# Branch weights by plain loads, no barriers between stages, and feed-forward groups from the last, in an eight-core encoder block

## The chip, the cores and the metric

One Trainium2 chip, all eight cores. Each core computes one of the eight batch elements by itself; the cores share the memory and nothing else. The metric is device microseconds of the slowest core, one launch, and of several launches the median.

## The reference, cut to what matters

Per batch element `x` is 4096 x 1024, float32.

```python
mod = silu(c) @ w_ada + b_ada                       # 6 x 1024: shift, scale, gate, twice
h = modulate(rmsnorm(x, norm1_g), sh1, sc1)
z = h @ w_in                                        # 1024 x 8208
qk, v_a, o_a, u_b, v_b, mg_pre, if_pre = split(z)
# branch A: conv over positions and silu on q, k; four heads of 256; matrix-memory recurrence
# in chunks, once forward and once backward over the sequence, the two summed
y_a = headnorm(mlstm_fwd(q, k, v) + mlstm_bwd(q, k, v)) * sigmoid(o_a)
# branch B: spatial gating in 128-position chunks
y_b = gelu(u_b) * (w_s @ layernorm(gelu(v_b)) + b_s)
mix = sigmoid(mg_a) * y_a + sigmoid(mg_b) * y_b
x = x + g1 * (mix @ w_out)
h2 = modulate(rmsnorm(x, norm2_g), sh2, sc2)
x = x + g2 * (square(relu(h2 @ w1)) @ w2)           # 1024 x 4096, 4096 x 1024
out = rmsnorm(x, normf_g)
```

## The kernel before, in words

All operations are recorded first (`SCH.op`, line 59) with the engine, the buffers read and written, and a cost. `Sched.schedule` (137) then simulates the engines with these costs and writes down one order per engine, inside each segment taking, of the ready operations, the one recorded first. Waits become semaphores. `barrier` (134) closes a segment: at its end SP waits for the last operation of every engine and for the last transfer of every semaphore, and every other engine waits for SP. Transfers are issued by SP (plain, one queue, in order) or by POOL (a second queue; these may change the type on the way, and it is how weights become bf16). SBUF is one arena that each segment lays out anew, so a segment's buffers can be loaded only behind the barrier.

Segment one, start and projection loop (417 to 632). Eight 1 MiB loads of `w_ada` give the first shift and scale. `p2_weight_loads` has POOL load six groups of 512 columns of `w_in` as bf16 into `wsgu`, the last two over bytes that held `w_ada`. The loop runs over 32 tiles of 128 positions. `norm1_a/b/t` make the tile's normalized transpose in `hT` (ACT, POOL, TensorE, ACT), `p2_proj` its six products of eight 512-column matmuls, banks 0 to 5; gelu and tanh empty them, `bn_stats` and `bn_aggr` (line 614) and DVE make the layernorm, 8 small matmuls the position mixing, and one store writes the 256 KB of the branch to `mix_d` from the single buffer `mxb`. TensorE's order per tile: gates of tile i, six groups of tile i+1, every third tile a modulation part (`mod_part`, 2 MiB of `w_ada` behind it), transposes of tile i+2, mixing of tile i. From tile 8 on `cast_weights` lets POOL copy one 256-column piece of `w_in` per tile to bf16 in DRAM (`wq_d`, `wg_d`, 20 pieces of 0.5 MB).

Segment two makes the gate sums (a chain of ACT, TensorE and DVE on bank 1). Segment three is the heads (line 910): `prep_part` makes q, k, v of one of 8 blocks of 512 positions per head, and `chunk_pair` does one forward chunk of head hF beside one backward chunk of head hF-1, so the first pass over the 32 chunks is forward only and the fifth backward only, from the last position down. Forward results go to `hf_d` (two buffers `hfo`) and are read back (three buffers `hfi`) by the backward chunk, whose result goes to `mixa_d`. Ten slots keep q, k, v for the backward pass. From block 6 on one POOL copy per block makes bf16 of `w_out`, `w1`, `w2` in DRAM (18 of 1 MB).

Segment four is the feed-forward: SP loads the 16 MB of `w1` and `w2`, `w_out` and the gains, and 16 groups of 256 positions follow, first to last. `load_group` loads and adds the two branches, `mix_out` and `resid` project and normalize them (bank 2), `ffn1` makes 128 hidden columns (banks 0, 1, 3) and `ffn2` adds them into banks 4 to 7. The next group's preparation is woven into the 32 steps of the current one.

Of the kernel before, what the change touches and what calls it, by code (L numbers as in the profile page):

```python
# [12 lines left out]
D = 1024  # L13
# [29 lines left out]
class Sched:  # L43
    def __init__(self):
        self.all = []
        self.res = {}
        self.seg = 0
        self.by_rank = set()
        self.lead = 0
        self.consts = []  # L50
# [72 lines left out]
    def alias(self, old, new):  # L123
# [13 lines left out]
    def schedule(self):  # L137
# [6 lines left out]
        for si, ops in enumerate(segs):  # L144
# [15 lines left out]
            left = len(ops)  # L160
            while left:
# [16 lines left out]
                o.fin = st + o.lat  # L178
                seg_order[e].append(o)
# [60 lines left out]
def build_program(debug=False, stop_after=99):  # L240
# [41 lines left out]
    with es:  # L282
# [12 lines left out]
        def alloc(shape, dt=F32):  # L295
# [3 lines left out]
            nb = n * (4 if dt == F32 else 2)  # L299
            nb = (nb + 31) // 32 * 32  # L300
            off = ptr[0]
            ptr[0] += nb
            assert (ptr[0] <= top[0] or off >= top[0]) and ptr[0] <= ARENA_WORDS * 4, ("arena overflow", ptr[0], top[0])
# [6 lines left out]
            return ap  # L310

        top = [ARENA_WORDS * 4]

        def alloc_top(shape, dt=F32):
            n = 1
            for s_ in shape[1:]:
                n *= s_
            nb = (n * (4 if dt == F32 else 2) + 31) // 32 * 32
            top[0] -= nb
            save = ptr[0]  # L320
            ptr[0] = top[0]
            ap = alloc(shape, dt)
            ptr[0] = save
# [17 lines left out]
        def DMA(q, o_ap, i_ap, reads, writes, sem, **kw):  # L341
            if q == "pool":
# [3 lines left out]
                          reads, writes, dsem=sem, occ=0.4 if q == "sp" else 1.5, lat=3.0 + nbytes / (200e3 if q == 'sp' else 120e3))  # L346
# [53 lines left out]
        n2gs = alloc([128, 8])  # L400
        base_ffn = ptr[0]
        cm = alloc([128, 640])
# [5 lines left out]
        cB = alloc([128, 8])  # L408
        bifs = alloc([128, 512])
        cws = alloc([128, 48])  # L410
        cbs = alloc([128, 16])
        bss = alloc([128, 8])
        for n, (dst, src) in enumerate([(ident, identb), (cm, cmask), (cB, c_b), (bifs, bifb), (cws, cwp), (cbs, cbp),
                           (bss, bsp), (n2gs, n2gp)]):
            SCH.consts.append(R("const", n))
            DMA("sp", dst, src, [], [R("const", n)], new_dsem())
# [778 lines left out]
```

How the kernel before makes its waits and increments, by code:

```python
    def replay(e, h):  # L1112
        for o in order[e]:
            for d in o.waits:
                if d.dsem is not None:
                    h.wait_ge(d.dsem.handle, d.dval)
                else:
                    h.wait_ge(esem[d.eng], d.count)
            if o.fn is None:
                if o.signal:
                    h.nop().then_inc(esem[e], 1)
                continue
            ins = o.fn(h)
            if o.dsem is not None:
                ins.then_inc(o.dsem.handle, 16)
            elif o.signal:
                ins.then_inc(esem[e], 1)
```

## Time and profile before

| | us |
|---|---|
| three runs | 2630.06, 2648.0, 2733.32; median 2648.0 |
| profiled execution | 2636.7 |
| its span on the slowest core (core 2) | 2635.1 |
| spans of the eight cores | 2600.2 to 2635.1 |
| busy: TensorE matmul, DVE, ACT, POOL | 2207.7, 1381.5, 1116.8, 907.5 |

The profile is that of one execution; its own time is the span of the slowest core and 1.6 us around it. Busy time is an average over stages; a stage's limit is read from windows of that stage and from what ended the waits in it. L345, L352, L372, L387 and L392 are the helpers that record transfers, matmuls, activations and two kinds of DVE or POOL operations, so such a line stands for many places of the kernel.

### The profile page before, as it was taken

To read this page: it belongs to the slowest core of one execution; us is meant where nothing else is said; L and a number is where in the kernel's file an instruction comes from. 1 tells how busy PE (TensorE), PEld (TensorE's weight loads), DVE (VectorE), ACT (ScalarE), POOL (GpSimd) and SP (SyncE) were. 2 spreads that over 40 slices of the span, in tenths; PEclk is the share of its full clock that TensorE was granted. 3 is DMA by queue.
4 is the path that set the end of the run, shared out by engine and by line. 5 is a ranking of instruction groups with operands and counts; after the bars stand their busy time and mean duration, and the time that the engine had idled before them with its cause. 6 is when DMAs were issued, how large, how long until landed. Compare 5 with 4: busy or idle time off the path is not lost.

```text
span 2635.1 us, 48575 instructions; the slowest of 8 cores (2600.2 to 2635.1 us)
## 1 busy us (share of the span) xinstructions
PE 2207.7 (84%) x14758; PEld 1336.7 (51%) x15024; DVE 1381.5 (52%) x3047; ACT 1116.8 (42%) x2252; POOL 907.5 (34%) x1087
## 2 busy tenths in 40 slices
PE   1198895685987999999997508999999999999997
PEld 0044442342554555555553205666666666666665
DVE  0166664564776887888787603333333333333432
ACT  0154442342665676676674402333333333333332
POOL 0155553441101665665566501222222222222222
PEclk9999998897999999999998858999999999999999
DMA  8728696631015455553122390111111111111110
GB/s 183 115 97 124 128 142 100 117 40 64 17 31 112 103 106 127 108 130 85 52 65 79 93 327 25 49 49 49 49 49 49 49 49 49 49 49 49 45 33 33
DMA packets 144073, 215.46 MB, mean 82 GB/s; under 512 B 14852, under 2 KB 101444, under 8 KB 139464
## 3 DMA queue, kind: packets, MB, share of 16 engines
q1 hardware_dynamic: 100968, 176.39, 21.1%
q0 software_dynamic: 42848, 35.95, 13.5%
q8 instruction: 124, 2.03, 0.3%
q14 instruction: 133, 1.09, 0.1%
HBM read 197.90 MB, written 79.71 MB: 105 GB/s over the span
## 4 chain that ended last, share of the span: by engine, by line
PE 68%; DMA 8%; DVE 7%; issue 6%; SPq 3%; ACT 3%; POOL 2%; another core or an unknown queue 2%; DVEq 0%; ACTq 0%; POOLq 0%
PE ps L352 67%; DVE arena L392 5%; SPq L345 3%; ACT arena L372 3%; DMA mix_d<-arena 3%; DMA arena<-b_ada 2%; DMA mod_d<-arena 2%; PE ps L364 1%; POOL arena L387 1%; DVE arena L387 1%; DMA arena<-mixa_d 1%; DVE arena L384 0%; DVE arena L886 0%; DMA hf_d<-arena 0%
## 5 line engine op out<-in xcount | busy, mean ns | idle before, releaser
L352 PE MATMUL ps<-arena 128*128 128x512 bf16 (+6 forms) x13734 | 2160.2, 320 | 338.2 <-DVE arena L387 92.0
L352 PEld LDWEIGHTS ps<-arena 128*128 128x128 bf16 (+1 forms) x14000 | 1272.1, 98 | 1181.0 <-issue 423.3
L387 POOL TENSOR_TENSOR arena<-arena 128x1 f32<-128x1 f32 (+3 forms) x654 | 707.9, 1089 | 1315.7 <-DVE arena L387 437.0
L392 DVE SCALAR_TENSOR_TENSOR arena<-ps,arena 128x256 bf16<-128x256 f32 (+6 forms) x1474 | 606.3, 414 | 664.3 <-ACT arena L372 519.7
L372 ACT ACTIVATE arena<-ps 128x256 f32<-128x256 f32 (+2 forms) x966 | 493.7, 524 | 1006.6 <-PE ps L352 741.7
L372 ACT ACTIVATE arena<-arena 128x256 bf16<-128x256 f32 (+5 forms) x546 | 394.4, 728 | 296.0 <-POOL arena L387 118.2
L392 DVE SCALAR_TENSOR_TENSOR arena<-arena 128x256 bf16<-128x256 f32 (+2 forms) x257 | 269.8, 1050 | 147.5 <-DMA mix_d<-arena 75.1
L372 ACT ACTIVATE arena<-ps,arena 128x256 bf16<-128x256 f32 (+3 forms) x512 | 254.7, 520 | 119.2 <-DVE arena L387 30.1
L387 DVE TENSOR_TENSOR arena<-ps,arena 128x512 bf16<-128x512 f32 (+4 forms) x294 | 168.9, 582 | 125.6 <-PE ps L352 114.0
L384 POOL TENSOR_SCALAR arena<-arena 128x1 f32<-128x1 f32 (+2 forms) x317 | 151.0, 479 | 151.2 <-ACT arena L372 116.6
L392 DVE SCALAR_TENSOR_TENSOR arena<-arena,ps 128x514 f32<-128x514 f32 x240 | 178.7, 745 | 32.5 <-PE ps L352 25.9
L364 PE MATMUL ps<-arena 128*128 128x128 bf16 x1024 | 80.6, 223 | 74.2 <-DVE arena L387 59.7
L364 PEld LDWEIGHTS ps<-arena 128*128 128x128 bf16 x1024 | 68.2, 99 | 102.0 <-issue 79.8
L387 DVE TENSOR_TENSOR arena<-arena 128x2 f32<-128x2 f32 (+2 forms) x162 | 51.7, 320 | 67.0 <-DMA arena<-mixa_d 57.0
L383 DVE TENSOR_SCALAR arena<-arena 128x1 f32<-128x1 f32 (+3 forms) x68 | 29.8, 440 | 76.7 <-DMA arena<-wsT 44.7
L599 DVE BATCH_NORM_STATS2 arena<-arena 128x6 f32<-128x512 f32 x64 | 41.7, 680 | 52.8 <-ACT arena L372 52.8
L776 POOL CAST arena<-arena 128x4 bf16<-128x4 f32 x64 | 13.7, 220 | 153.1 <-DVE arena L387 119.6
L384 DVE TENSOR_SCALAR arena<-arena 128x1 f32<-128x1 f32 (+1 forms) x128 | 33.9, 265 | 56.1 <-ACT arena L372 55.9
L372 ACT ACT_TABLE_LOAD x4 | 5.1, 1283 | 90.8 <-PE ps L352 51.5
L372 ACT ACTIVATION_READ_ACCUMULATOR arena<-arena 128x1 f32 x224 | 42.8, 191 | 0.0
L384 DVE TENSOR_SCALAR arena<-ps,arena 128x128 bf16<-128x128 bf16 x128 | 37.5, 334 | 7.8 <-ACT arena L372 5.8
L886 DVE RECIPROCAL arena<-arena 128x2 f32<-128x2 f32 (+1 forms) x160 | 26.1, 163 | 13.6 <-DVE arena L392 0.8
(15 smaller groups left out, 57.8 us busy)
## 6 DMA issues: line engine op xcount, KB each, us to landing
arena<-x SPq DMA_DIRECT2D x64, 512.0 KB, 4.8
arena<-w_ada SPq DMA_DIRECT2D x8, 2048.0 KB, 12.1
hf_d<-arena SPq DMA_DIRECT2D x128, 128.0 KB, 2.4
arena<-hf_d SPq DMA_DIRECT2D x128, 128.0 KB, 2.3
w_d<-w POOLq DMA_DIRECT2D x16, 1024.0 KB, 9.4
arena<-w_d SPq DMA_DIRECT2D x16, 1024.0 KB, 26.2
out<-arena SPq DMA_DIRECT2D x32, 512.0 KB, 3.2
arena<-w_ada SPq DMA_DIRECT2D x8, 1024.0 KB, 35.7
```

The costliest lines, as they stand in the source:

```text
L345: return SCH.op(q, lambda e, o_ap=o_ap, i_ap=i_ap, kw=kw: e.dma_start(out=o_ap, in_=i_ap, **kw), reads, writes, dsem=sem, occ=0.4 if q == ...
L352: ins = e.matmul(o_, l_, r_, start=st, stop=sp)
L364: ins = e.transpose(o_, i_, ident)
L372: return SCH.op("act", lambda e, o_=o_, i_=i_, func=func, kw=kw: e.activation(o_, i_, func, **kw), reads, writes, occ=t)
L383: return E(eng, lambda e, o_=o_, i_=i_: e.tensor_scalar(o_, i_, s1, None, op0), reads, writes, t)
L384: return E(eng, lambda e, o_=o_, i_=i_: e.tensor_scalar(o_, i_, s1, s2, op0, op1), reads, writes, t)
L387: return E(eng, lambda e, o_=o_, a_=a_, b_=b_, op=op: e.tensor_tensor(o_, a_, b_, op), reads, writes, 0.6 if op == ALU.pow else vcost(eng, ...
L392: e.scalar_tensor_tensor(o_, a_, sc, b_, op0, op1), reads, writes, vcost("dve", o_))
L599: E("dve", lambda e, o_=st2[:, sb + hh * 6:sb + hh * 6 + 6], i_=gv[k][:, cs]: e.bn_stats(o_, i_), [R("gv", k, hh)], [R("st2", i % 4, hh)], ...
L776: E("pool", lambda e, o_=vS[nm][k_][:, :, 256], i_=gsc["u" + nm][:, c0:c0 + 13:4]: e.tensor_copy(o_, i_), [RGS], [R("v", nm, k_, 0), R("v" ...
L886: E("dve", lambda e, o_=rd, i_=dn: e.reciprocal(o_, i_), [RSM], [RSM], 0.2)
```

## The change

- The six projection groups are loaded by SP as float32 into parts of the later `hT` and a staging area (`hst`), and cast to bf16 by ACT and DVE, four pieces each (`cast_group`). `w_ada` is loaded first, constants in the order of need.
- All barriers go; there is one segment. `alloc` takes the owners of a buffer and, where a buffer covers bytes of an older one, makes its first write wait for the operations on exactly those (`alias`). `hT` is laid out by blocks of 512 positions, so that it comes free block by block.
- In the simulation, transfers of one queue now follow one another.
- Three of the 20 casting copies stay in the loop (tiles 20 to 22); 17 go to the heads' blocks 1 to 9, two per block, and the feed-forward's start at block 10 instead of 6.
- The loop's store leaves from `vn` (two buffers), `b_ada` and `mod_d` have four semaphores each, and the transposes of tile i+2 stand before the last two groups of tile i+1.
- The feed-forward's buffers are placed where bytes come free first (`place`), its groups run from the last to the first, `h2t` also receives the second branch, and the first four `ffn1` use only banks 0 and 1. ACT's square of the heads writes into `mxo` instead of a buffer of its own.

```diff
-            assert r.lw is None and not r.rd, key
-            r.rd = list(prev)
+            assert r.lw is None, key
+            r.rd = list({o.gid: o for o in r.rd + prev}.values())
...
+                if o.dsem is not None:
+                    qfree[e] = max(qfree[e], st + 1.0) + o.lat - 3.0
+                    o.fin = max(o.fin, qfree[e] + 2.0)
...
+            for r in regions:
+                if r[0] < off + nb and off < r[1]:
+                    assert r[2] and keys, ("no owner", shape, r)
+                    old += r[2]
+            regions.append((off, off + nb, keys))
+            if old:
+                SCH.alias(old, keys)
...
-                DMA("pool", wsgu[g], w_in[:, c0:c0 + 512].rearrange("(kc p) n -> p kc n", p=128),
-                    [R("wad", 4)] if n == 0 else [], [R("wsgu", g)], None)
...
+            DMA("sp", hst[b].rearrange("p (k n) -> p k n", k=8), w_in[:, c0:c0 + 512].rearrange("(kc p) n -> p kc n", p=128),
+                [], [R("stg", b)], stg_sem[b])
...
+                if q % 2:
+                    ACTF(o_, i_, AF.Copy, [R("stg", b)], [R("wsgu", g, q)])
+                else:
+                    E("dve", lambda e, o_=o_, i_=i_: e.tensor_copy(o_, i_), [R("stg", b)], [R("wsgu", g, q)], 0.75)
...
-                cast_weights(i + 3)
+                if 20 <= i < 23:
+                    cast_piece("q", 0, i - 20, [R("ss", i)])
...
             if i + 1 < NT:
-                p2_proj(i + 1)
+                p2_proj(i + 1, (2, 3, 0, 1))
+            if i + 2 < NT:
+                norm1_t(i + 2)
+            if i + 1 < NT:
+                p2_proj(i + 1, (4, 5))
...
-            STT(mxb[k], sg[k], 1.0, gu[k], ALU.add, ALU.mult, ryb + rsg, [R("mxb")])
-            DMA("sp", mix_d[i * 128:(i + 1) * 128, :], mxb[k], [R("mxb")], [RM(i)], mxb_sem[k])
-        SCH.barrier()
+            STT(vn[k], sg[k], 1.0, gu[k], ALU.add, ALU.mult, ryb + rsg, [R("vn", k)])
+            DMA("sp", mix_d[i * 128:(i + 1) * 128, :], vn[k], [R("vn", k)], [RM(i)], mxb_sem[k])
...
-        SCH.barrier()
...
-                ACTF(junk3, hs[k2], AF.Square, [R("hs", k2)], [R("junk3"), RS2], accum_out=sml[:, so + 4:so + 5])
+                ACTF(mxo[k2], hs[k2], AF.Square, [R("hs", k2)], [R("mxo", k2), RS2], accum_out=sml[:, so + 4:so + 5])
...
-                if nxt >= 6 and nxt < 6 + len(casts):
-                    dst, src, rr = casts[nxt - 6]
-                    DMA("pool", dst, src, [R("P", "F", (nxt % 8) % 2)], [rr], None)
-        SCH.barrier()
...
+                pace = [R("P", "F", (nxt % 8) % 2)]
+                for kind, h_, j_ in pieces[2 * nxt - 2:2 * nxt]:
+                    cast_piece(kind, h_, j_, pace)
+                if nxt == 5:
+                    load_og(0)
+                if nxt >= 10 and nxt < 10 + len(casts):
+                    dst, src, rr = casts[nxt - 10]
+                    DMA("pool", dst, src, pace, [rr], None)
...
+            for o_ in range(base_ffn // 32, len(when) - nu + 1):
+                m = max(when[o_:o_ + nu])
+                if m < 99 and (best is None or m < best[0]):
+                    best = (m, o_)
...
-                DMA("sp", mai, mixa_d[ts_, :], [R("mixa_d", i, hh_) for hh_ in range(4)], [R("mai")], mai_sem)
+                DMA("sp", h2t, mixa_d[ts_, :], [R("mixa_d", i, hh_) for hh_ in range(4)], [R("h2t")], mai_sem)
...
+        order_g = list(range(NG - 1, -1, -1))
...
-            c3 = (g * 32 + ft) % 3
-            bk = (0, 1, 3)[c3]
+            c3 = fctr[0] % 3
+            bk = (0, 1, 3)[c3] if fctr[0] >= 4 else fctr[0] % 2
+            fctr[0] += 1
...
-        for g in range(NG):
-            steps = p4_steps(g + 1) if g + 1 < NG else {}
+        for n, g in enumerate(order_g):
+            nx = order_g[n + 1] if n + 1 < NG else None
+            steps = p4_steps(nx) if nx is not None else {}
```

## Rows read from the trace of the kernel before

**Rows 1.** The page's first part: busy us, share of the span, instructions of each engine.
```profile
PE 2207.7 (84%) x14758; PEld 1336.7 (51%) x15024; DVE 1381.5 (52%) x3047; ACT 1116.8 (42%) x2252; POOL 907.5 (34%) x1087
```

**Rows 2.** Windows: us; busy PE, PEld, DVE, ACT, POOL; clock, DMA share, GB/s.
```profile
0.00:131.00 131.00, 19.35 (x80) 3.33 (x80) 9.43 (x13) 9.34 (x13) 15.45 (x18) 1.00 0.83 149
...
156.00:624.00 468.00, 375.50 (x2624) 188.68 (x2664) 286.62 (x539) 189.15 (x293) 224.73 (x134) 0.93 0.61 100
624.00:659.00 35.00, 7.60 (x37) 4.25 (x39) 9.04 (x23) 6.45 (x14) 0.38 (x2) 0.61 0.26 98
...
1393.00:1501.00 108.00, 83.15 (x409) 38.37 (x414) 82.95 (x229) 57.08 (x132) 72.79 (x133) 0.94 0.22 63
1501.00:1599.00 98.00, 14.10 (x64) 6.36 (x66) 9.80 (x22) 7.34 (x14) 6.09 (x4) 0.57 0.76 255
1599.00:2619.00 1020.00, 1013.07 (x6968) 675.20 (x7101) 388.86 (x870) 344.81 (x812) 207.44 (x135) 1.00 0.14 45
```

**Rows 3.** Order of time, TensorE, start of the projections: start, us, instruction [idle before].
```profile
131.65 2.90 PE L352 MATMUL ps<-arena 128*128 128x512 bf16 x7 [41.62 <-DMA arena<-w_in]
...
155.94 4.27 PE L352 MATMUL ps<-arena 128*128 128x512 bf16 x22 [1.08 <-ACT arena L372]
```

**Rows 4.** Windows of all cores, feed-forward weight load: core 2, then core 3.
```profile
1520.00:1540.00 20.00, 0.00 (x0) 0.00 (x0) 0.17 (x1) 0.00 (x0) 0.00 (x0) 0.50 0.96 277
...
1520.00:1540.00 20.00, 8.16 (x24) 2.84 (x24) 1.38 (x2) 1.02 (x1) 0.00 (x0) 0.51 0.99 359
```

**Rows 5.** Order of time, ACT: one pass of 1,024 columns, f32 to bf16.
```profile
155.69 1.06 ACT L372 ACTIVATE arena<-arena 128x1024 bf16<-128x1024 f32 x1
```

**Rows 6.** Order of time, DVE, line 614: one aggregate per tile.
```profile
162.51 0.21 DVE L614 BATCH_NORM_AGGREGATE arena<-arena 128x2 f32<-128x12 f32 x1
...
270.01 0.21 DVE L614 BATCH_NORM_AGGREGATE arena<-arena 128x2 f32<-128x12 f32 x1
...
308.82 0.21 DVE L614 BATCH_NORM_AGGREGATE arena<-arena 128x2 f32<-128x12 f32 x1
...
557.10 0.21 DVE L614 BATCH_NORM_AGGREGATE arena<-arena 128x2 f32<-128x12 f32 x1
...
619.32 0.21 DVE L614 BATCH_NORM_AGGREGATE arena<-arena 128x2 f32<-128x12 f32 x1
```

**Rows 7.** Waits of the projection loop: waiter, awaited, total us, times, longest.
```profile
DVE arena L392 <- DMA mix_d<-arena: 75.1, 9, 25.9
```

**Rows 8.** Stores of mix_d, issue to landing: before, then during the casting copies.
```profile
DMA to landing us min/median/max: 2.0/2.0/2.2
...
DMA to landing us min/median/max: 2.4/10.5/24.0
```

**Rows 9.** DMA queues from 210 to 400 us: packets, MB, share of 16 engines.
```profile
q0 software_dynamic: 12911, 6.51, 55.1%
```

**Rows 10.** Order of time between loop and heads, DVE, ACT and TensorE.
```profile
629.70 0.17 DVE L387 TENSOR_TENSOR arena<-ps,arena 128x16 f32<-128x16 f32 x1
...
639.78 1.28 ACT L372 ACT_TABLE_LOAD   x1 [15.46 <-SPq L1121]
...
647.71 0.36 DVE L383 TENSOR_SCALAR arena<-arena 128x128 f32<-128x128 f32 x2 [1.30 <-ACT arena L372]
...
658.74 6.48 PE L352 MATMUL ps<-arena 128*128 128x512 bf16 x36 [2.12 <-ACT arena L372]
```

**Rows 11.** Stores of hf_d: 690 to 780 us; then landing with casts, 870 to 1000.
```profile
L345 SPq DMA_DIRECT2D hf_d<-arena x21: 319/320/320, 690.6 to 775.5; - x21
...
DMA to landing us min/median/max: 1.7/1.7/2.4
...
DMA to landing us min/median/max: 1.9/4.0/7.7
```

**Rows 12.** Order of time, TensorE: the first second products of the feed-forward.
```profile
1603.63 8.63 PE L352 MATMUL ps<-arena 128*128 128x512 bf16 x58
```

**Rows 13.** Order of time, SP's queue, after the last head.
```profile
1510.57 15.55 SPq L345 DMA_DIRECT2D arena<-w_d  x7
```

More of the change, by code:

```diff
@@ new lines, in build_program @@
+        st2 = alloc([128, 4 * 16], F32, [(nm, m) for nm in ("mv", "ve2", "rs2") for m in range(4)]
+                    + [("st2", m, hh) for m in range(4) for hh in range(2)])
+        wg = alloc([128, 8, 16], BF16, ["wg"])
+        cact = alloc([128, 8], F32, ["cact"])
+        bh = alloc([128, 8], F32, ["bh"])
+        G = alloc([128, 32, 16], F32, ["gates"])
+        base_a = ptr[0]
+        row = alloc([128, 512], F32, [("row", j) for j in range(4)])
+        bada = alloc([128, 512], F32, [("bada", j) for j in range(4)])
@@ L476, in build_program @@
+        for j in range(4):
+            DMA("sp", bada[32 * j:32 * j + 1, :], b_ada[0:1, j * 512:(j + 1) * 512], [], [R("bada", j)], new_dsem())
+        load_x(0)
+        DMA("sp", n1s, n1gb, [], [R("lgs")], new_dsem())
+        load_const(2)
+        ACTF(cact, cB, AF.Silu, [R("const", 0)], [R("cact")])
         for kc in range(8):
@@ L550, in build_program @@
         wst_sem = new_dsem()
-        b2sem = new_dsem()
-        rowsem = new_dsem()
+        b2sem = [new_dsem() for _ in range(4)]
+        rowsem = [new_dsem() for _ in range(4)]
         def mod_load(n):
@@ new lines, in build_program, with freed @@
+                if nxt == 5:
[3 more added lines that the diff above has]
+                    DMA("pool", dst, src, pace, [rr], None)
+        when = [9] * (ARENA_WORDS // 8)
+        def freed(keys, t):
+            for r in regions:
+                if r[2] and all(k in keys for k in r[2]):
+                    for u in range(r[0] // 32, r[1] // 32):
+                        when[u] = t
+        now = {("wqkv",), ("halo", 0)} | {("kT", k, j) for k in range(2) for j in range(2)} | {("acc", k) for k in range(3)}
@@ new lines, in build_program @@
+        now |= {("v", "F", k, j) for k in range(2) for j in range(2)} | {("P", "F", k) for k in range(2)}
+        now |= {("Chat", "F"), ("Cbf", "F", 0), ("Cbf", "F", 1), ("hfo", 0), ("hfo", 1)} | {("halo", c_) for c_ in range(4)}
+        for s_ in range(NS):
+            now |= {("q", s_, 0), ("q", s_, 1), ("kt", s_), ("v", "B", s_, 0), ("v", "B", s_, 1), ("P", "B", s_)}
+        freed(now, 0)
+        for k in range(8):
+            s_ = slot_of[(3, 7 - k)]
+            freed({("q", s_, 0), ("q", s_, 1), ("kt", s_), ("v", "B", s_, 0), ("v", "B", s_, 1), ("P", "B", s_)}, k + 1)
+            freed({("hT", 4 * (7 - k) + j) for j in range(4)}, k + 1)
@@ new lines, in build_program, with place @@
+        for u in range(base_ffn // 32):
+            when[u] = 99
+        def place(shape, dt, res):
+            n = 1
+            for q in shape[1:]:
+                n *= q
+            nu = (n * (4 if dt == F32 else 2) + 31) // 32
+            best = None
+            for o_ in range(base_ffn // 32, len(when) - nu + 1):
+                m = max(when[o_:o_ + nu])
+                if m < 99 and (best is None or m < best[0]):
+                    best = (m, o_)
+            assert best is not None, ("no room", shape)
+            for u in range(best[1], best[1] + nu):
+                when[u] = 99
+            return alloc(shape, dt, res, at=best[1] * 32)
```

509 lines of the change are left out of this document (262 added, 247 removed).

## The prediction

> **What bounds the kernel now.** I read the shares of busy time first, then a table of windows by stage, then the matrix engine's own order of time inside the weak stages. TensorE is busy 84% of the span [rows 1], but the average hides five stages with different limits [rows 2]. From 1599 to 2619 us the feed-forward runs with TensorE busy 1013 of 1020 us at granted clock 1.00: no edit of this change alters its instruction counts, so nothing is to be had there. The loss lies elsewhere. For 131 us TensorE does next to nothing while DMA is 0.83 busy. In the projection loop (156 to 624) it is busy 375 of 468 us at a granted clock of 0.93, with DMA 0.61 busy. Between loop and heads (624 to 659) it works 7.6 of 35 us, and after the last head (1501 to 1599) 14.1 of 98 us while 255 GB/s of feed-forward weights arrive. The reader is to see in [rows 2] that three of these four holes are waits for bytes behind a barrier or a queue, not for an engine.
>
> **Term 1, the start.** Now the six branch weights come as casting loads on POOL's queue; the first projection begins at 131.65, released by w_in, and the third tile at 155.94 [rows 3]. The change loads them as f32 on SP into the later hT area and casts them on ACT and DVE. SP must then deliver, before the sixth group is whole: 8 MiB of w_ada (8.39 MB), six groups of 2 MiB (12.58 MB), three x tiles (1.57), the gains and LayerNorm rows (1.57) and constants (0.7), 24.8 MB. What a core gets from plain loads while all eight load is seen at 1520 to 1540: 277 GB/s on core 2, 359 on core 3 [rows 4]. I take 320, so 78 us, and 4 us for issue and landing, about twice what small transfers take [rows 8, 11]: 82. The last cast (two copies of 1,024 columns on each of two engines, 1.06 us for such a pass on ACT [rows 5]) and its product add about 4, tile 1 another 11, so the third tile starts near 98 instead of 155.9: 57 us less. At 359 GB/s it is 66 less, at 277 it is 46 less; if the 149 GB/s of today's first 131 us [rows 2] is all there is, 166 us of transfer make it 26 more. The casts themselves cost some 13 us on ACT, hidden because ACT is busy 9.3 of the 131 us [rows 2]; without that cover they would cost those 13. SP gets new waits, each reload of a staging half on the products or casts that read it; behind it stand x loads 1 to 3, which are small and wanted later.
>
> **Term 2, the projection loop.** The tiles can be counted by the variance aggregate (line 614), one per tile: 162.51 for tile 2, 619.32 for tile 31, 456.8 us for 29 tiles. Undisturbed stretches are shorter: 270.01 to 308.82 is three tiles with one modulation part among them, 38.8 us; the last five tiles, without modulation, take 62.2 [rows 6]. Eight such triples and five tiles make 372.7, so 84 us are stall. The list of waits names nearly all of it: DVE waits 75.1 us in nine pieces for the store of mix_d [rows 7], which landed in 2.0 us before the casting copies began and in 10.5 (median) to 24.0 us while they ran [rows 8]. Those copies took 55.1% of the 16 engines over 190 us for 6.51 MB [rows 9], 16 us per MB, 8.4 us for a piece of 0.52 MB. The change leaves 3 of the 20 pieces here, gives b_ada and mod_d four semaphores each so that SP no longer waits for one load before issuing the next, and lets the store leave from two vn buffers in turn instead of one. What stays is eight 2 MiB loads of w_ada in the store's queue: I leave 15 of the 84 us. The transposes of tile i+2 move ahead of the last two projection groups; today TensorE idles 1.08 us per tile for their copy [rows 3], 31 us over 29 tiles, of which I take 11, since DVE (287 busy of 468) and POOL chains are close behind. Sum 84 - 15 + 11 = 80 less; bounds 42 (half the stall stays) and 115 (all stall and all idle go).
>
> **Term 3, loop to heads.** Two barriers, the gate arithmetic and the load of the first head's weights stand in line: the gates' last column is ready at 629.70, but their chain runs only from 639.78 to 648.07, and the heads' products from 658.74 [rows 10]. Without barriers the head weights are there before (their three casts are issued at tiles 20 to 22), the chain of 8.3 us can start at 630 and ends at 638. The first convolution product needs none of it; the second uses bank 1, which the gate sums hold until then. So the stream resumes near 639 instead of 659: 20 less (10 if the slots wait for the loop's last buffers, 28 if the products fill the gate chain).
>
> **Term 4, what the heads take over.** The other 17 pieces go into blocks 1 to 9, two per block: 17 x 8.4 = 143 us of all DMA engines, against 136 us for the forward-only pass. There the store of hf_d has two buffers and comes every 4.25 us (21 stores from 690.6 to 775.5; 32 chunks are the 136), landing in 1.7; with one cast per block it lands in 4.0, at most 7.7 [rows 11]. Two periods are 8.5, so it still fits, narrowly, and the 1.5 MB weight load between heads gets slower. I charge 10 more; bounds 0 (only work is added, so no gain) and 40. The rule that bears on this, in the Trainium skill's page DMA: Bandwidth & Descriptors, section Queues, rings and completion order: each DMA engine takes turns between queue rows, and within one row descriptors are consumed in order. By the first half casts on POOL's queue can at most about double a small SP transfer, and the charge would be nearly 0 and the sum 10 less; by the second half it is large SP loads that hurt SP's small ones. The trace does not quite agree with the first: 4.0 against 1.7 us in [rows 11] is more than a doubling.
>
> **Term 5, last pass and feed-forward.** The backward pass of the last head takes 108 us for 32 chunks with TensorE busy 83 and DMA 0.22 [rows 2]. It runs from the last token to the first, and the change starts the feed-forward at the last group and lets each of its buffers wait only for the bytes it covers. So mix, residual, norm and the first products of group 15 move beside the pass, on banks 0 to 2; the second products need banks 4 to 7, which the recurrence holds until its end. They then start near 1500; today they start at 1603.6 [rows 12]: 104 less. The price is paid in the pass. About 25 MB (255 GB/s over 98 us) now share SP's queue with hf_d loads (three buffers, some 10 us ahead) and mixa stores (two buffers; ACT's square now writes there too, so it waits for the store, with the recurrence's state copy queued behind it on ACT). SP needs 15.55 us to issue seven 1 MiB loads when the engines are full [rows 13], 2.2 us each, and the loads come in bursts of about 2 MB whenever a block is freed, some 6 us at 320 GB/s, every 13 us. I charge 2 us for each of 8 bursts and 10 for the moved ACT, DVE and PE work on the chain: 26. Net 78 less; bounds 104 and 26 (all 25 MB at 320 GB/s, 78 us, land on the pass).
>
> The sum: 57 + 80 + 20 - 10 + 78 = 225 less. The profiled execution took 2636.7 us for its span of 2635.1; 2636.7 - 225 = 2411.7, 2412. The runs' median, 2648, lies 11 above it and the fastest 7 below, so I leave the number as it is.
>
> **Rivals.** (a) The last pass becomes the queue's: nothing of the 25 MB hides; for it speaks that SP issues in order, against it that DMA has 0.78 to spare there. 2412 + 52 = 2464. (b) The start stays at 149 GB/s, bound by memory that eight cores share: 2412 + 57 + 26 = 2495; against it stand 277 to 359 in [rows 4]. (c) Everything hides: no charge on the pass, no remaining stall and all idle of the loop: 2412 - 26 - 15 - 20 = 2351. (d) It does not do what it says: placement leaves the big weights no room until the pass ends, so they come as late as now and the feed-forward gains nothing: 2412 + 78 = 2490. Against it: two of ten head slots and the projection buffers are free at the pass's start. (e) Slower: in the forward-only pass the saturated queue makes hf_d land as late as mix_d did at worst, 24.0 us [rows 8]. With two buffers a chunk then takes 12.0 instead of 4.25, 32 chunks 248 us, and the total is 2412 - 10 + 248 = 2650. It decides from a landing of about 23 us on; against it stands the maximum of 7.7 in [rows 11].
>
> **How the numbers follow.** My forecast gets 0.55, (a) 0.12, (b) 0.08, (c) 0.15, (d) 0.06, (e) 0.04. The range from 2345 to 2490 takes in (a), (c) and (d) and leaves out (b), (e) and the far ends of the terms. A measurement of this kernel can tell about 2% from no change, some 53 us; all cases but (e) are faster by more, and I keep a little for cases that I have not seen: faster 0.95, within 2% 0.03, slower 0.02.
>
> **What would show it.** Right: the first 512-column products near 50 to 60 us and the third tile near 98; aggregates some 12.5 us apart with no wait for mix_d above a few us; no hole at 1.0 idle between loop and heads; second feed-forward products within a few us of the last backward chunk; TensorE's granted clock near 1.00 through the loop. Wrong: hf_d landing above 8 us in the forward-only pass, backward chunks of more than 4.5 us, or a first feed-forward group that stalls on w1 or w2.

## The result, and the profile after

The changed kernel takes 2501 us (four runs, median 2500.95) beside 2639 for the kernel before on the same chip; the ratio is 0.949, 95% interval 0.942 to 0.956. Between the two profiled executions (2636.7 and 2501.95) that is 135 us, and the forecast was 225: at 2412, with a range up to 2490, it was too low, by 89 us and by 11 beyond the range. (Ratios leave out executions in which the cores of one half of the chip ran at a lower clock.) The profiled execution took 2501.95 us, its span on the slowest core, again core 2, is 2500.4.

The page begins with these lines; TensorE is now busy 89% of the span instead of 84% [rows 1].

```profile
span 2500.4 us, 49035 instructions; the slowest of 8 cores (2469.1 to 2500.4 us)
## 1 busy us (share of the span) xinstructions
PE 2237.1 (89%) x15024; PEld 1339.4 (54%) x15024; DVE 1410.4 (56%) x3059; ACT 1126.3 (45%) x2268; POOL 902.1 (36%) x1081
```

To place the loss I cut both executions at the same events: the variance aggregates of the loop, and the first and last store and load of hf_d. These are, first of the kernel before and then of the changed one, the instructions that touch hf_d, with their count and the start of the first and the last.

```profile
L345 SPq DMA_DIRECT2D hf_d<-arena x128: 319/384/1832, 690.6 to 1399.5; - x128
L345 SPq DMA_DIRECT2D arena<-hf_d x128: 319/320/1032, 813.9 to 1490.4; - x128
```

```profile
L348 SPq DMA_DIRECT2D hf_d<-arena x128: 319/384/2331, 583.2 to 1350.5; - x128
L348 SPq DMA_DIRECT2D arena<-hf_d x128: 319/320/854, 769.3 to 1466.5; - x128
```

The aggregates of the changed kernel (tiles 2, 15, 16, 17, 18 and 31; before: [rows 6]):

```profile
118.78 0.21 DVE L648 BATCH_NORM_AGGREGATE arena<-arena 128x2 f32<-128x12 f32 x1
...
301.94 0.21 DVE L648 BATCH_NORM_AGGREGATE arena<-arena 128x2 f32<-128x12 f32 x1
324.67 0.21 DVE L648 BATCH_NORM_AGGREGATE arena<-arena 128x2 f32<-128x12 f32 x1
352.50 0.21 DVE L648 BATCH_NORM_AGGREGATE arena<-arena 128x2 f32<-128x12 f32 x1
377.59 0.21 DVE L648 BATCH_NORM_AGGREGATE arena<-arena 128x2 f32<-128x12 f32 x1
...
538.70 0.21 DVE L648 BATCH_NORM_AGGREGATE arena<-arena 128x2 f32<-128x12 f32 x1
```

Differences of these starts give the account of core 2:

| stretch, us | before | after | change | forecast |
|---|---|---|---|---|
| start to aggregate of tile 2 | 162.5 | 118.8 | -44 | -57 (term 1) |
| aggregate of tile 2 to tile 31 | 456.8 | 419.9 | -37 | -80 (term 2) |
| to the first store of hf_d | 71.3 | 44.5 | -27 | -20 (term 3) |
| first store to first load (forward-only pass) | 123.3 | 186.1 | +63 | +10 (term 4) |
| first load to last store (passes 1 to 3) | 585.6 | 581.2 | -4 | 0 |
| last store to the end (last pass, feed-forward) | 1235.6 | 1149.9 | -86 | -78 (term 5) |
| sum | 2635.1 | 2500.4 | -135 | -225 |

Two terms carry most of the miss of 90: the forward-only pass (53 us) and the projection loop (43); the start adds 13, and three rows give 19 back. The table of windows of the changed kernel, core 2, shows both holes, from 295 to 375 us and from 583 to 769 (columns as in [rows 2]):

```profile
60.00:137.00 77.00, 42.36 (x190) 18.23 (x191) 29.02 (x51) 28.02 (x37) 19.95 (x14) 0.80 0.70 198
137.00:295.00 158.00, 151.83 (x1134) 76.76 (x1132) 124.49 (x218) 85.31 (x133) 97.84 (x53) 1.00 0.36 123
295.00:375.00 80.00, 47.02 (x311) 22.83 (x309) 31.22 (x62) 21.87 (x34) 24.03 (x16) 0.81 0.69 83
375.00:539.00 164.00, 159.56 (x1140) 80.68 (x1141) 130.67 (x235) 76.29 (x120) 77.66 (x43) 0.98 0.24 84
...
583.00:769.00 186.00, 126.47 (x791) 74.65 (x789) 96.27 (x238) 89.97 (x156) 20.07 (x36) 0.83 0.65 76
...
1351.00:1479.00 128.00, 103.91 (x571) 52.58 (x569) 100.28 (x249) 65.65 (x153) 81.53 (x132) 0.94 0.55 173
```

In two stretches, 295 to 375 and 583 to 769 us, TensorE is busy only 59% and 68% of the time, at a granted clock of 0.81 and 0.83, and the DMA engines are busy 0.69 and 0.65 while they move 83 and 76 GB/s. In the last pass the feed-forward loads move 173 GB/s at a share of 0.55. Busy engines that move little: those are the stretches with casting copies. The list of waits and the list of transfers from 295 to 375, the three casts left in the loop:

```profile
DVE arena L395 <- DMA mix_d<-arena: 41.3, 3, 20.3
ACT arena L375 <- DMA arena<-x: 35.7, 4, 14.7
```

```profile
q0 software_dynamic: 3120, 1.57, 50.3%
q1 hardware_dynamic: 3118, 5.00, 17.9%
...
wq_d<-w_in POOLq DMA_DIRECT2D x3, 512.0 KB, 21.7
mix_d<-arena SPq DMA_DIRECT2D x3, 256.0 KB, 17.7
```

Three copies of 0.52 MB hold the 16 engines for half of 80 us, and a store of mix_d beside them lands after 17.7 us (median) instead of 2.0 [rows 8]. Tiles 16, 17 and 18 take 22.7, 27.8 and 25.1 us instead of 12.5. The same views of the forward-only pass (waits from 583 to 769; transfers and landing of hf_d from 590 to 760):

```profile
ACT arena L375 <- DMA hf_d<-arena: 51.6, 8, 11.1
PE ps L355 <- DMA arena<-wg_d: 9.7, 1, 9.7
```

```profile
q0 software_dynamic: 14533, 7.33, 59.7%
...
wq_d<-w_in POOLq DMA_DIRECT2D x9, 512.0 KB, 19.4
...
DMA to landing us min/median/max: 1.7/8.3/19.1
```

The pass is 63 us longer than before; in it ACT waits 51.6 us to write a chunk's result into a buffer whose store has not landed, and TensorE 9.7 us for the first output-gate weights. The casting copies also read the buffer that paces them, and its next writer must wait for them; no engine but SP waits for a casting copy in this pass, and SP once, 7.5 us, before it issues the output gate's weights.

### The profile page after: what moved, and what is told of

Same layout as the page of the kernel before. It is cut to its first block, busy times and chain, and to the rows that moved or that the text cites. A ratio compares the mean times of both kernels' runs of the same rounds, so it can differ in the third digit from the quotient of the medians.

```text
span 2500.4 us, 49035 instructions; the slowest of 8 cores (2469.1 to 2500.4 us)
## 1 busy us (share of the span) xinstructions
PE 2237.1 (89%) x15024; PEld 1339.4 (54%) x15024; DVE 1410.4 (56%) x3059; ACT 1126.3 (45%) x2268; POOL 902.1 (36%) x1081
## 3 DMA queue, kind: packets, MB, share of 16 engines
q0 software_dynamic: 36608, 29.66, 11.3%
## 4 chain that ended last, share of the span: by engine, by line
PE 67%; DVE 9%; DMA 8%; issue 7%; SPq 4%; ACT 2%; POOL 2%; DVEq 0%; ACTq 0%; POOLq 0%
PE ps L355 66%; DVE arena L395 6%; SPq L348 4%; DMA mix_d<-arena 2%; ACT arena L375 2%; DMA hf_d<-arena 2%; PE ps L367 2%; POOL arena L390 2%; DMA arena<-w_in 1%; DMA wg_d<-w_in 1%; DVE arena L390 1%; DMA arena<-wg_d 1%; POOL arena L387 0%; DMA arena<-wq_d 0%; DVEq L1216 0%
## 5 line engine op out<-in xcount | busy, mean ns | idle before, releaser
L355 PE MATMUL ps<-arena 128*128 128x256 bf16 (+6 forms) x14000 | 2191.1, 323 | 227.6 <-ACT arena L375 79.1
L375 ACT ACTIVATE arena<-arena 128x514 bf16<-128x514 f32 (+5 forms) x558 | 403.6, 733 | 336.7 <-DVE arena L395 92.7
L395 DVE SCALAR_TENSOR_TENSOR arena<-arena 128x256 bf16<-128x256 f32 (+2 forms) x257 | 284.2, 1107 | 80.9 <-DMA mix_d<-arena 43.8
L375 ACT ACTIVATE arena<-ps,arena 128x256 f32<-128x256 f32 (+3 forms) x512 | 255.4, 519 | 154.3 <-DMA hf_d<-arena 52.7
L390 DVE TENSOR_TENSOR arena<-ps,arena 128x512 bf16<-128x512 f32 (+4 forms) x294 | 169.9, 583 | 139.5 <-PE ps L355 136.5
L532 DVE CAST arena<-arena 128x1024 bf16<-128x1024 f32 x12 | 12.1, 1051 | 27.1 <-DMA arena<-w_in 27.1
```

Source lines behind the costliest of these rows:

```text
L355: ins = e.matmul(o_, l_, r_, start=st, stop=sp)
L375: return SCH.op("act", lambda e, o_=o_, i_=i_, func=func, kw=kw: e.activation(o_, i_, func, **kw), reads, writes, occ=t)
L390: return E(eng, lambda e, o_=o_, a_=a_, b_=b_, op=op: e.tensor_tensor(o_, a_, b_, op), reads, writes, 0.6 if op == ALU.pow else vcost(eng, ...
L395: e.scalar_tensor_tensor(o_, a_, sc, b_, op0, op1), reads, writes, vcost("dve", o_))
L532: E("dve", lambda e, o_=o_, i_=i_: e.tensor_copy(o_, i_), [R("stg", b)], [R("wsgu", g, q)], 0.75)
```

## The experiments

All kernels are compared by stretches like those of the account, in us, as medians over the eight cores (the lower of the two middle ones), each core cut at its own events (so a row need not add up). The loop is taken from the aggregate of tile 0 here, and "tail" is the last load of hf_d to the end. The time is that of the profiled execution. The runs come from several chips, so across groups of runs the ratio is the better guide. Unless it is said otherwise, an edit is made in the changed kernel.

| kernel | time | ratio to before (95%) | start to tile 0 | loop, tile 0 to 31 | to first store | forward-only pass | passes 1 to 3 | last pass | tail |
|---|---|---|---|---|---|---|---|---|---|
| before | 2636.7 | 1 | 135 | 468 | 71.5 | 123 | 586 | 91 | 1146 |
| changed | 2502.0 | 0.949 (0.942-0.956) | 85 | 442 | 48 | 173 | 582 | 115 | 1034 |
| one piece a block | 2514.9 | 0.956 (0.947-0.964) | 86 | 443 | 45 | 146 | 621 | 116 | 1034 |
| six store buffers | 2503.7 | 0.947 (0.941-0.953) | 86 | 443 | 45 | 163 | 583 | 114 | 1034 |
| loop casts in quarters | 2474.0 | 0.937 (0.931-0.943) | 85 | 412 | 47 | 173 | 587 | 116 | 1034 |
| barrier before feed-forward | 2570.8 | 0.978 (0.971-0.985) | 87 | 445 | 45 | 168 | 583 | 92 | 1124 |
| head casts in quarters | 2477.0 | 0.943 (0.937-0.949) | 86 | 447 | 45 | 135 | 599 | 116 | 1034 |
| both in quarters | 2438.5 | 0.928 (0.923-0.932) | 85 | 412 | 45 | 135 | 597 | 116 | 1034 |
| b_ada later | 2525.9 | 0.957 (0.950-0.963) | 85 | 444 | 45 | 178 | 586 | 115 | 1033 |
| barrier before heads | 2509.4 | 0.955 (0.949-0.962) | 86 | 441 | 52 | 174 | 584 | 113 | 1033 |
| 4 KB rows | 2491.0 | 0.950 (0.942-0.957) | 81 | 429 | 45 | 180 | 589 | 114 | 1033 |
| both in quarters, transposes back | 2470.4 | 0.939 (0.932-0.946) | 87 | 438 | 44 | 138 | 599 | 116 | 1034 |
| both, two quarters a chunk | 2446.8 | 0.932 (0.925-0.940) | 86 | 411 | 45 | 155 | 585 | 115 | 1035 |
| all three | 2422.9 | 0.925 (0.921-0.929) | 80 | 401 | 46 | 135 | 600 | 116 | 1034 |

**One casting piece per block.** The pieces were reordered by the head that needs them, the output gate's first load moved one block later, and the feed-forward's copies moved from block 10 to 14.

```diff
-                for kind, h_, j_ in pieces[2 * nxt - 2:2 * nxt]:
+                for kind, h_, j_ in pieces[nxt - 1:nxt]:
                     cast_piece(kind, h_, j_, pace)
```

> One casting piece per block over 17 blocks instead of two over 9 (feed-forward casts from block 14 instead of 10). Theory A, a store of hf_d lands only after the casting copies that were queued when it was issued (two pieces 17 us, one 8.4 us, against 8.5 us that two buffers allow): landings at most about 9 us, the forward-only pass (first hf_d store to first hf_d load) back from 186 to some 125 to 130 us, time near 2445. Theory B, what counts is the bytes that the casts move, wherever they stand: half of them still lie in that pass, so half of the 63 us stays, time near 2470. If the pass is long for another reason: no change, 2501.

A miss in the time for both theories. The forward-only pass gave back 27 of its 50 us, about the half that theory B named, but passes 1 to 3 lost 40. The waits on transfers of core 2, first in the forward-only pass, then from its end to 1150 us:

```profile
ACT arena L375 <- DMA hf_d<-arena: 25.8, 4, 12.9
PE ps L355 <- DMA arena<-wg_d: 12.2, 1, 12.2
```

```profile
ACT arena L375 <- DMA mixa_d<-arena: 22.5, 8, 7.9
DVE arena L395 <- DMA arena<-hf_d: 19.2, 1, 19.2
ACT arena L375 <- DMA hf_d<-arena: 12.8, 4, 8.2
```

A single piece still made stores land after up to 16.4 us, and the seven single pieces in the pass of core 2 took 8.9 to 17.4 us themselves, so "8.4 us, against 8.5 us that two buffers allow" was wrong. That a piece moved into another pass takes its damage along is argued, not shown: the feed-forward's copies moved as well, on core 2 both kinds were issued side by side from 891 to 1002 us, and two thirds of these waits fall after 930.

**Six buffers for the store.** In the forward-only pass four buffers that only backward chunks use (`y2`, `hs`) take stores in turn with the two of `hfo`.

```diff
+                ho, rh, sh = hfo[k2], R("hfo", k2), hfo_sem[k2]
+                if hB is None and t % 6 > 1:
+                    k6 = t % 6 - 2
+                    ho, rh, sh = (y2 + hs)[k6], R(("y2", "hs")[k6 // 2], k6 % 2), xho_sem[k6]
-                ACTF(hfo[k2], ...
+                ACTF(ho, ...
```

> Casts as in the changed kernel, but in the forward-only pass the hf_d store leaves from six buffers in turn instead of two (25 us of slack at 4.25 us a chunk). Theory A: landings stay at 17 us, the waits of ACT for hf_d (51.6 us) go, some 10 us of wait for head weights stay: time near 2450. Theory B, the pass is bound by DMA bytes: the wait moves to another transfer, 2490 or more.

The stores landed even later (median 11.3 us on core 1) and ACT no longer waited for them, as theory A says; POOL, which writes two of the borrowed buffers, waited once, 10.0 us. But only 10 us came of it: on core 1 these waits stand in the pass, where the changed kernel's core 1 had none of them and its core 2 9.7 and 1.0.

```profile
PE ps L355 <- DMA arena<-wg_d: 20.7, 1, 20.7
...
PE ps L355 <- DMA arena<-wq_d: 7.7, 1, 7.7
```

So theory B's consequence came true, in the time too: slack for one transfer hands the wait to the next one behind the same copies. That the pass is bound by bytes, theory B's reason, is not shown by it. The weights of the output gate are wanted early because the planner put the first gate product of pass 1 into the middle of pass 0 (at 642 us on the changed kernel's core 2, in a pass from 583 to 769), and TensorE's order is fixed: until the load lands everything behind it stands.

**Loop casts in quarters.** The same 1.57 MB in the same rows of 512 bytes, but as twelve copies of a quarter, one per tile.

```diff
-                if 20 <= i < 23:
-                    cast_piece("q", 0, i - 20, [R("ss", i)])
+                if 16 <= i < 28:
+                    j_, u_ = (i - 16) // 4, 2 * ((i - 16) % 4)
+                    DMA("pool", wq_d[0][:, u_:u_ + 2, j_ * 256:(j_ + 1) * 256], ...
```

> The three casts left in the projection loop cut into twelve quarters, one per tile from tile 16 to 27, same bytes and rows. Theory A (a store waits for the burst ahead of it): a quarter takes some 2 us, stores of mix_d land within 5 us, no tile over 14 us, the 38 us of tiles 15 to 18 go: time near 2465. Theory B (bytes): the 38 us are spread over twelve tiles, some 3 us each, time near 2500.

Theory A: the loop is 30 us shorter, all tiles from 16 on take 10.9 to 14.7 us (one 15.3, on one core). A quarter takes 4.0 us (median) instead of the expected 2, and the stores beside them land within 3.6 us on core 2 and 6.1 on the slowest. The transfers of core 2 from 250 to 420 us, to be held against the fence of 295 to 375 above:

```profile
q0 software_dynamic: 3248, 1.57, 11.9%
...
mix_d<-arena SPq DMA_DIRECT2D x14, 256.0 KB, 2.9
wq_d<-w_in POOLq DMA_DIRECT2D x11, 128.0 KB, 4.0
```

The same bytes also became cheaper: 11.9% of 170 us is 20 us of all engines, where three long copies took 50.3% of 80, 40 us.

**Barrier back before the feed-forward.**

```diff
+        SCH.barrier()
+        SCH.by_rank.add(SCH.seg)
         when = [9] * (ARENA_WORDS // 8)
```

The second line keeps the planner's rule of order in the new segment.

> The barrier put back between the heads and the feed-forward, groups still from the last, nothing else. If the overlap with the last backward pass is worth what the trace says (128.7 us from last hf_d store to second products instead of 204.1): 2501 + 73 = 2574, with the last pass 25 us shorter and the feed-forward start 98 us later. If the gain came with the order of the groups and the placement instead: near 2530.

As expected, 69 us more: the last pass is 23 us shorter (92 instead of 115), the tail 91 longer (1124 instead of 1034). Last-pass windows, the changed kernel's core 2 and then this kernel's core 3:

```profile
1351.00:1466.00 115.00, 94.51 (x516) 47.61 (x515) 90.27 (x225) 58.94 (x135) 72.34 (x117) 0.94 0.56 178
```

```profile
1351.00:1442.00 91.00, 73.14 (x366) 30.94 (x364) 73.23 (x202) 47.81 (x114) 61.68 (x111) 1.00 0.23 65
```

The pass pays beside engine work moved into it, 21 us of TensorE and 17 of DVE. With this barrier the tail is still 21 us shorter than before (1124 to 1146); what of the other edits does that was not tried alone.

**Head casts in quarters.** One quarter per chunk over 68 chunks, without making the paced buffer wait for the copy; as with one piece a block, the pieces are reordered and the feed-forward's copies start at block 14, and the output gate's first load is issued one block earlier.

```diff
+                    for kind, h_, j_ in pieces[(pctr[0] - 1) // 4:(pctr[0] + 3) // 4]:
+                        cast_quarter(kind, h_, j_, 2 * ((pctr[0] - 1) % 4), [R("sml", (pctr[0] - 1) % NSM)])
-                for kind, h_, j_ in pieces[2 * nxt - 2:2 * nxt]:
-                    cast_piece(kind, h_, j_, pace)
```

> The 17 casting pieces of the heads cut into quarters (0.13 MB, 256 rows of 512 bytes each), one per chunk over 68 chunks, feed-forward casts from block 14; the three casts in the loop as they were. Theory A' (a queue of casting rows ahead makes small stores and the next head's weights late; what counts is how many are queued at once): hf_d stores land within 5 us, no wait of TensorE for wg_d, the forward-only pass back from a median of 173 us over the cores to some 125, passes 1 to 3 at 582 to 590: time near 2455. Theory B (bytes and rows, wherever they stand): as much is lost as in the run with one piece per block, some 2500 to 2525.

Mostly theory A', though stores land after up to 8.8 us instead of 5: the forward-only pass is 135 us instead of 173, 12 above the kernel before, and on core 2 these are all its waits on transfers and its landing of hf_d:

```profile
ACT arena L375 <- DMA hf_d<-arena: 2.6, 1, 2.6
PE ps L355 <- DMA arena<-wq_d: 0.9, 1, 0.9
```

```profile
DMA to landing us min/median/max: 1.7/3.1/8.8
```

The time is 22 us above what theory A' gave: 10 in the pass, 17 in passes 1 to 3 (599 against 582).

**Both sets of quarters.** The two edits above together.

> The quarters of the heads and the quarters of the loop together. If the two losses are independent, 30 to 35 us less than the quarters of the heads alone: near 2420. If the shorter loop only lets the heads start earlier into the same queue, no more than 10 less.

Independent: 2438.5, 38.5 less than the head quarters alone; loop 412, pass 135.

**Later b_ada rows.**

```diff
-                ..., [], [R("bada", j)], b2sem[j])
+                ..., [R("ss", 3 + 3 * n)], [R("bada", j)], b2sem[j])
```

> One dependence added: the small b_ada rows of the first modulation part wait for the fourth tile's norm like their w_ada load does, which moves them in SP's queue behind the fifth and sixth w_in load. Theory S (SP stood 22 us issuing these four rows while DMA was 0.4 to 0.5 busy, and the last two groups were issued late): the last groups come 10 to 15 us sooner, time near 2488. Theory R (the start is bound by the rate at which w_in's 2 KB rows arrive, 211 GB/s over the first 140 us): under 4 us, time near 2499.

Theory R, as far as the start goes: the last cast stands at 136.5 on core 2, as before the edit (136.75). SP's rows of the changed kernel and of this one show why:

```profile
42.48 23.57 SPq L348 DMA_DIRECT2D arena<-w_in  x4
66.20 22.14 SPq L348 DMA_DIRECT2D arena<-b_ada  x4
```

```profile
43.16 23.46 SPq L348 DMA_DIRECT2D arena<-w_in  x4
66.82 19.58 SPq L348 DMA_DIRECT2D arena<-lngb  x1
```

What stands behind the four w_in loads is stuck some 20 us in the issue in both kernels; the four rows of 512 bytes were only the next in line. (The time is higher than the changed kernel's; the stretches put that into a forward-only pass of 170 to 194 us, whose burst is the same, and two cores with a loop of 463 and 469. The cause of that spread was not tried.)

**Barrier back between loop and heads.**

```diff
+        SCH.barrier()
+        SCH.by_rank.add(SCH.seg)
         ptr[0] = base_a
         gsc = {nm: ...
```

> The barrier between projection loop and heads put back, nothing else. If its removal is worth what the trace says (last variance aggregate to first hf_d store 48 us instead of 71.5): 23 us more, 2524. If the gate chain and the load of the first head's weights set that stretch anyway: under 8 us more.

Seven us in all, three of them in this stretch: the removal of this barrier is not what made it 23 us shorter. TensorE on core 1 after the barrier:

```profile
546.30 2.42 PE L355 MATMUL ps<-arena 128*128 128x128 f32 x8 [7.96 <-ACT arena L375]
551.00 5.31 PE L355 MATMUL ps<-arena 128*128 128x14 bf16 x29 [2.27 <-DMA arena<-wq_d]
```

The heads' first products start right behind the gate sums, because SP issues the head's weights at 544.15, before the gate chain ends. In the kernel before a second barrier stood after the gates, and SP issued their first weights only behind it, at 648.21 us on core 2 [rows 10]. TensorE of that core:

```profile
641.93 2.42 PE L352 MATMUL ps<-arena 128*128 128x128 f32 x8 [8.78 <-ACT arena L372]
653.56 3.06 PE L352 MATMUL ps<-arena 128*128 128x512 bf16 x7 [9.21 <-DMA arena<-wg_d]
```

From the gate sums to the heads' first product that is 11.6 us instead of 4.7, some 7 of the 20 that the first barrier leaves. The kernel with the second barrier alone was not run, so what made the other 13 stays open.

**4 KB rows.** Two groups' columns and half of the depth per load instead of one group's columns and all of it.

```diff
-            DMA("sp", hst[b]..., w_in[:, c0:c0 + 512]...
+            DMA("sp", hst[b]..., w_in[hk * 512:hk * 512 + 512, c0:c0 + 1024]...
```

> The six 2 MiB loads of w_in in rows of 4 KB (two groups' columns and half of the depth) instead of 2 KB, same bytes; the casts read the same amounts. Theory D (the number of rows, not the bytes, sets the rate from 42 to 136 us): the last cast, at 136 us now, comes 25 us or more sooner, time near 2480. Theory M (what eight cores draw from memory at once, some 211 GB/s each, sets it): under 5 us, time near 2500.

Theory D for the start, though with 18 us rather than 25. The last cast of core 2, changed kernel, then this one:

```profile
136.75 3.31 DVE L532 CAST arena<-arena 128x1024 bf16<-128x1024 f32 x2
```

```profile
118.87 2.60 DVE L535 CAST arena<-arena 128x1024 bf16<-128x1024 f32 x2
```

The core draws 262 GB/s from 60 to 120 us instead of 198 from 60 to 137, at a DMA share of 0.83 instead of 0.70. The Trainium skill's page Perfetto Trace Analysis, section DMA Optimizations, advises batching small transfers into larger ones, with 2 KB into 4 or 8 KB as its example; with a load's rows taken as such transfers, this pair of runs agrees with it. The time itself fell only by 11, and the ratio to the kernel before not at all (0.950): the forward-only pass and passes 1 to 3 each took 7 of the gain back.

**Transposes back in their old place**, on the kernel with both sets of quarters.

```diff
-                p2_proj(i + 1, (2, 3, 0, 1))
+                p2_proj(i + 1)
             if i + 2 < NT:
                 norm1_t(i + 2)
-            if i + 1 < NT:
-                p2_proj(i + 1, (4, 5))
```

> On the kernel with both sets of quarters (2442), the transposes of tile i+2 put back behind all six projection groups. The prediction gave the move 11 us of 31: then the loop is 11 longer, 412 to 423, time near 2453. If DVE's and ACT's chains hide it: the loop stays within 3 us.

A miss on size: the loop is 438 instead of 412, 26 us, more than twice the expected 11. DVE and ACT hide little of it; three tiles take 40.9 us (15.9, 12.0, 13.0) instead of 37.5 (14.7, 10.9, 11.9).

**Two quarters a chunk**, on the same kernel, feed-forward casts from block 10.

```diff
-                    for kind, h_, j_ in pieces[(pctr[0] - 1) // 4:(pctr[0] + 3) // 4]:
-                        cast_quarter(kind, h_, j_, 2 * ((pctr[0] - 1) % 4), ...
+                    for kind, h_, j_ in pieces[(pctr[0] - 1) // 2:(pctr[0] + 1) // 2]:
+                        for u_ in range(4 * ((pctr[0] - 1) % 2), 4 * ((pctr[0] - 1) % 2) + 4, 2):
+                            cast_quarter(kind, h_, j_, u_, ...
```

> On the kernel with both sets of quarters (2442), two quarters per chunk over 34 chunks instead of one over 68, feed-forward casts from block 10 again. If passes 1 to 3 lose their 15 us (597 against 582) to the quarters in them: some 10 to 15 less there, against some 5 to 10 more in the forward-only pass (two quarters queued at once), time 2435 to 2445. If the burst is what counts even at two: the forward-only pass back above 150, time near 2455.

Passes 1 to 3 give back 12 us, as the first theory says, and the forward-only pass loses 20, twice the upper end of what that theory allowed and past the 150 that the second named. The feed-forward's copies moved too, so the 12 are not put down to the quarters alone. Two quarters a chunk are more than the engines clear: on core 2 up to six were queued at a time, with one a chunk up to three.

**All three edits together**: quarters in the loop and in the heads, 4 KB rows.

> The quarters of the loop, the quarters of the heads and the 4 KB rows together. If the three are independent: 2442 less the 16 us by which the 4 KB rows bring the last variance aggregate forward, near 2426, below both kernels. If the earlier loop falls into the same queue as the casts again: near 2440.

2422.9, ratio 0.925 (0.921 to 0.929), median of six runs 2427, as expected if the three are independent (2426): below the kernel before by 202 us on the same chip and below the changed kernel, on another, by some 74. Its loop is 11 us shorter than with both sets of quarters and its start 5 us earlier (tile 0 at 79.9 against 85.4).

## Why the prediction was wrong, by its steps

**The step that failed most is the charge of term 4**: "with one cast per block it lands in 4.0, at most 7.7", therefore with two periods of slack it "still fits, narrowly", therefore 10 us with 40 as the far end. It measured +50 over the cores, +63 on core 2. The landing was taken from the wrong copies: [rows 11] stood beside the feed-forward's copies, one a block with rows of 1 to 2 KB; those moved here come two a block, with rows of 512 bytes, 2048 rows at once. The price per byte was right (59.7% of 170 us over 7.33 MB is 13.8 us per MB, against the 16 taken from [rows 9]); what the sum lacked is that a small transfer waits for the copies queued when it is issued. The runs give the price of a queue in the forward-only pass (all counts from core 2; queued are rows whose copy was issued and had not landed):

| rows of 512 bytes issued at once | such rows issued in the pass | most rows queued | largest landing of hf_d | pass, median of the cores |
|---|---|---|---|---|
| 2048 | 14336 | 4096 | 19.1 | 173 |
| 512 | 15360 | 1536 | 16.1 | 155 |
| 1024 | 7168 | 2048 | 16.4 | 146 |
| 256 | 7680 | 768 | 8.8 | 135 |

At about the same number of rows in the pass the smaller portions win by 18 and by 11 us. Half the rows win 20 to 27, but the portions are halved there too, so the share of the number alone is not separated. The queue itself shows in the single stores: over all cores of these four kernels, sorted by the rows queued when a store of hf_d was issued, the median landing is 1.7 us with none, 3.3 with 512, 4.1 to 8.4 with 1024 (by kernel), 10.3 with 1536, 12.3 with 2048 and 14.8 with 3072.

Rival (e), "hf_d land as late as mix_d did", named the mechanism and got 0.04. Its threshold of 23 us was computed for every chunk; at 17 to 19 us for some chunks of each block a quarter of its price came due. The sign of being wrong, "hf_d landing above 8 us", was met. The rule of taking turns, read as "at most about double", does not hold here: 19.1 against 1.7 us. The Trainium skill's page DMA: Bandwidth & Descriptors, section Queues, rings and completion order, adds that an engine drains a whole packet from one row before it switches, 9 to 17 descriptors as a rule and 64 at most; as an estimate, one piece's 1024 rows over 16 engines are 64 each, so a piece could be one packet. What the profile counts as packets of POOL's queue are single rows here (1.57 MB in 3120), so no run shows that unit. A wait for one piece alone would not grow further, though, and with quarters (16 rows an engine) the landing grows with every further quarter queued, from 3.3 us with two to 10.3 with six: waiting for one turn, of a row or of a piece, does not explain the lateness, and why a store waits for so much of the queue stays open.

**Term 2** was short by 43. Its largest error is one sentence: "15 of the 84 us" names only the loads of w_ada, and the three casts left in the loop got no price of their own. They cost 30 alone, shown by their quarters (412 against 442), and 38 on core 2, 23 more than the 15. Another 18 are the start's tail: tiles 3, 4 and 5 stand 22.0, 18.1 and 15.9 us after the one ahead of them on core 2. TensorE is busy 19.3 of the 20 us from 140 to 160 there; I read this as the work that waited for the last weights, whole only at 140. Undisturbed tiles came out 2 us below the sum: three with a modulation part take 37.5 instead of 38.8, the last five 60.0 instead of 62.2, 13 us in all where the moved transposes were to give 11. That move is worth 26 on the kernel with quarters, but without it those three tiles take 40.9, more than in the kernel before, so something else in the loop seems to have become dearer; what, was not tried. The last 3 of the 43 are spread over other tiles.

**Term 1** failed in the rate. "I take 320" came from loads of 8 KB rows [rows 4]; w_in came in rows of 2 KB, and the core drew 198 GB/s from 60 to 137 us. Its lower rate, 277, was too high for these rows as well, and rival (b)'s 149 too low; that its 2495 lies near the measured 2501 is luck. Rows of 4 KB bring the last cast 18 us forward. That the term missed by only 13 is luck as well: the last cast, reckoned near 86, stands at 136.75, but the aggregate of tile 2 reads only the first two of the six groups, and the rest of the delay came due in term 2.

**Term 3** had about the right size (27 for 20). Of its two barriers the first is worth 3 us in this stretch; the second accounts for some 7 in the trace, and the rest is open.

**Term 5** was right, 86 for 78, though 10 of the 86 fell behind the point that it reckoned to: the second products come 128.7 us after the last store of hf_d instead of 204.1, 75 us, and the feed-forward behind them is 10 shorter, which was not forecast. The second products start right behind the pass, as foreseen ("within a few us of the last backward chunk"):

```profile
1476.09 1.57 PE L355 MATMUL ps<-arena 128*128 128x257 bf16 x11 [2.27 <-DVE arena L387]
1479.19 6.08 PE L355 MATMUL ps<-arena 128*128 128x512 bf16 x20 [1.53 <-DVE arena L395]
```

The charge of 26 on the pass measured 24, but its split, 16 for bursts on SP's queue and 10 for engine work, looks the other way round: 21 us more of TensorE's work against the run with the barrier, 5.7 us of waits for transfers on core 2; the two were not tried apart. Rivals (a) and (d) fall with this, and (c), by which everything hides, with terms 2 and 4.

So the forecast's 225 were nearly within the plan's reach: with quarters and longer rows it takes 2427 on another chip, 202 below the kernel before there.

## What to carry to other kernels

Price a casting copy by the rows it leaves queued, and not by its bytes alone: bytes over bandwidth says whether the engines suffice, the queued rows say how late every small transfer beside it lands, and that is to be held against the slack of the buffer waiting for it. Cut such copies until one takes about the period of the smallest store beside it, issue no more of them in a period than are done in one, and look for all waiters behind the same queue before giving one of them more buffers. Take a load's rate from rows of the same length, and a landing from beside the same kind of copy.

## What the runs showed of the hardware that was not expected

Cut copies were cheaper for the engines, not only shorter: per row of 512 bytes, as share of 16 engines times time over packets, the three long pieces in the loop took 206 ns (50.3% of 80 us, 3120 packets) and the quarters 100 ns (11.9% of 170 us, 3248 packets). In the forward-only pass it was 112 ns in pieces (59.7% of 170 us, 14533 packets) and 82 in quarters (31.4% of 138 us, 8432 packets). Length is not all of it: uncut copies in the loop of the kernel before took 130 ns [rows 9]. What the engines do in the rest of the 206 ns was not measured.

SP's issue of four transfers of one row of 512 bytes each took 22.14 us, and in their place that of a 0.5 MB load 19.58, both behind four 2 MiB loads whose own issue took 23.5. In this pair the wait is paid by whichever instruction stands next, so a long issue can name the loads ahead of it and not itself.
